# One block of a pooling and gated DeltaNet mixer on one core: GpSimd's slot order turned, the third modulation matrix and the third weight tile's split moved in the prologue

## The chip, the cores and the metric

One core of one Trainium2 chip. The metric is the device time of one execution in microseconds (us); the times below are the median of several runs. Engines: TensorE (PE, its weight load PEld), VectorE (DVE), ScalarE (ACT), GpSimd (POOL), and the Sync engine's queue (SP), which issues every DMA of this kernel.

## The reference

Cut to what matters (one layer, DEPTH is 1; 2048 prompt rows, and 8 single sample rows that go through the same weights):

```python
mod = silu(c) @ w_ada + b_ada                 # 1024 x 3072: shift, scale, gate
h = rms_norm(x, pre_norm_w) * (1 + scale) + shift
proj = h @ w_in                               # 1024 x 3080
u_a, z_a, qkv, z_b, b_raw, a_raw = split(proj)
y_a = pool_mix(u_a) * silu(z_a)               # causal means over 2, 4, 8, 16 rows, then a 128x128 product a group
q, k, v = causal_conv_silu(qkv), l2-normalized q and k
beta, g = sigmoid(b_raw), -exp(a_log) * softplus(a_raw + dt_bias)
o, S = gdn_chunked(q, k, v, g, beta)          # delta rule in chunks; S = S * decay + kg.T @ v_new
y_b = rms_norm(o, o_norm_w) * silu(z_b)
x = x + gate * rms_norm(concat(y_a, y_b) @ w_out, post_norm_w)
```

## The kernel before

The 2048 rows are done in four blocks (`it` 0 to 3) of 512. A block goes through 32 weight tiles: 24 of the input projection (`tile`, 8 k steps each) and 8 of the output projection (`out_tile`). Every product is made of three matmuls, high part times high part, high times low, low times high (L2096 to L2098, L2133 to L2135), so a weight tile exists as two halves of words: ScalarE casts the raw weights to the high part (`halves_hi`, L890), GpSimd subtracts it from the raw ones for the low part (`halves_lo`, L1872; in the prologue VectorE, `first_lo`, does so for tiles 0 and 1). Each of them works in two instructions of half a tile. This is done in block 0 only, two tiles ahead of the product; the Sync queue stores the split tile (`kept_w`), and later blocks load it back. The raw halves go through three buffers: the load of half n is issued when the split of half n - 3 is done. ScalarE and GpSimd are in-order, so a cast that waits for its load holds all that is queued behind it, and so does a GpSimd half.

Ahead of block 0 stands a prologue. `modulate(j, e)` multiplies half e of w_ada's piece j (L2012); VectorE copies the result (L1145, `row_copy`), `turn_rows(j)` turns it on TensorE (L2021), and VectorE makes shift and scale of four row tiles from two pieces (`first_factors`, L1162, L1165). `front_pe(m)` transposes row tile m of x (L1997), ScalarE applies shift and scale (`first_h`, L898), VectorE makes hi and lo (`first_halves`, L1172, L1124). `first_tiles` interleaves this with the first k steps of weight tiles 0 and 1 and the gate products (L2105, L2106). The bank of row tile 7's transpose is free when row tile 4's high part is made.

In a block the first 12 tiles run with VectorE's convolution (L1227, L1230), the decay sums (L2286 to L2289, which need gg, L1626), and, from tile 8 on, the substitution that inverts the 32 x 32 blocks (L1316, L1319). Then follow 27 slots, `for slot, (c, p, sc, q, parts) in enumerate(PLAN)`, the same list on every engine. A slot holds some k steps of tiles 12 to 23 (`parts`, 8 for a tile), a step of chunk c's inverse, and a step q of the scan over chunk sc. What GpSimd does in slots:

- sdec (L1943), the state times its decay, in the slots with q = 0 (5, 10, 15, 20); it is read in q = 2, four slots later (L1759)
- the power of the output norm (`on`, L1946) in slots 10, 15, 20, 25; odb in slot 4 (L1951)
- `front_rx` (L1848, L1850) in slot 15, not in the last block: the norm of the next block's rows, which waits for four squares on ScalarE (L846) and lets VectorE multiply these rows (L1120)
- `u_tile`, the pooling windows, in slots 4, 7, 9 and 15 (L1891 to L1915), 1 to 4 additions each; VectorE's pooled (L1684) waits for them in slots 7, 9, 13 and 18
- in block 0 `split_lo`, two halves of a weight tile, in slots 0, 1, 4, 7, 10, 13, 15, 18, 21 and 24

VectorE is in-order too: behind pooled in slot 18 stand wb (L1706), mt (L1293), the gating products (L1350, L1572), and TensorE needs these for its work in slot 19 (L2146), the state product (ve, ktok) among it.

Of the kernel before, what the change touches and what calls it, by code (L numbers as in the profile page):

```python
# [23 lines left out]
ALU = mybir.AluOpType  # L24
# [12 lines left out]
NQ = 12  # L37
# [4 lines left out]
NW = 32  # L42
# [19 lines left out]
WS = 3  # L62
# [237 lines left out]
def layer_kernel(nc, a):  # L300
    ctx = ExitStack()
    with ctx:
# [210 lines left out]
        def bc(col, n=C):  # L513

            return col.unsqueeze(2).to_broadcast([P, H, n])
# [348 lines left out]
        def _(act):  # L864
# [17 lines left out]
            def halves_hi(t, halves=range(2)):  # L882

                for e in halves:
                    n = 2 * t + e
                    act.wait_ge(raw_in[n % WR], 16 * (n // WR + 1))
                    if e == 0 and t >= WS:
                        act.wait_ge(*proj(0, t - WS))
                        act.wait_ge(*kept_done(t - WS))
                    nc.scalar.activation(wsl[:, t % WS, 0, e * (KT // 2):(e + 1) * (KT // 2)], wraw[:, n % WR], ACT.Copy  # L890
                                         ).then_inc(w_hi, 1)
# [14 lines left out]
            for hf in range(2):  # L906
                if hf:
                    halves_hi(1, range(1, 2))
                act.wait_ge(s_half, 3 * (hf + 1))
                for m in range(4 * hf, 4 * hf + 4):  # L910
                    first_h(m)
            def split_hi(it, t):

                if it == 0 and t + WS - 1 < NW:
                    halves_hi(t + WS - 1)

            def tile(it, t):
# [925 lines left out]
        def front_rx(pool, it):  # L1843
            pool.wait_ge(*xsq(it, 3))
            if it is not PROLOGUE:
                pool.wait_ge(*xn(it, -1))
            held(pool)
            nc.gpsimd.tensor_scalar(rx0[:], ssx[:], 1.0 / DM, EPS, ALU.mult, ALU.add).then_inc(rx_0.sem, 1)  # L1848
            pool.wait_ge(*rx_0(it, 0))
            nc.gpsimd.tensor_tensor(rx[:], rx0[:], mhalf[:, 0:4], ALU.pow).then_inc(rx_f.sem, 1)  # L1850

        @block.gpsimd
        def _(pool):
# [21 lines left out]
            def split_lo(it, t):  # L1875

                if it == 0 and t + WS - 1 < NW:
                    halves_lo(t + WS - 1)
# [43 lines left out]
            def block_of(it, last=False):  # L1922
                enter(it)
                for t in range(NQ):
                    split_lo(it, t)
                pool.wait_ge(*ss_ev(it, H - 1))
                pool.wait_ge(*sk_f(it, -1))
                held(pool)
                nc.gpsimd.tensor_scalar(sk0[:], ssb[:, 0:4].rearrange("p h c -> p c h"), EPS, None, ALU.add).then_inc(sk_0.sem, 1)
                pool.wait_ge(*sk_0(it, 0))  # L1930
                pool.wait_ge(*rv_f(it, -1))
                nc.gpsimd.tensor_tensor(sk[:].rearrange("p c h -> p (c h)"), sk0[:].rearrange("p c h -> p (c h)"), half[:], ALU.pow).then_inc(sk_f.sem, 1)
                for slot, (c, p, sc, q, parts) in enumerate(PLAN):
                    norm, step_ = norm_step(slot)
                    for n in parts:
                        if n <= PARTS and n % 8 == 0:
                            split_lo(it, NQ + n // 8)
                    if sc is not None and q == 0:
                        pool.wait_ge(*g_eg(it, 0))
                        pool.wait_ge(*s_f(it, sc - 1))  # L1940
                        if it == 0 and sc == 0:
                            pool.wait_ge(s_gate, 2)
                        nc.gpsimd.tensor_tensor(sdec[:], st[:], bc(eg[:, 1, sc]), ALU.mult).then_inc(sdec_f.sem, 1)  # L1943
                    if norm is not None and step_ == 1:
                        pool.wait_ge(*o_n(it, norm))
                        nc.gpsimd.tensor_tensor(on[:], on0[:], mhalf[:, 0:H], ALU.pow).then_inc(o_rt.sem, 1)  # L1946
                    if slot == QT_SLOT + 2:
                        pool.wait_ge(*o_n(it, -1))
                        pool.wait_ge(*qt_f(it, 0))
                        held(pool)  # L1950
                        nc.gpsimd.tensor_scalar(odb[:], ssb[:, 4:8].rearrange("p h c -> p c h"), EPS, EPS * P, ALU.add, ALU.mult).then_inc(odb_0.sem, 1)  # L1951
                    if slot == FRONT + 1 and not last:
                        front_rx(pool, it)
                    for n in parts:
                        if n % 8 == 7 and tile_kind(NQ + n // 8)[0] == "u":
                            u_tile(it, NQ + n // 8)

                    if last and slot == 0:
                        pool.wait_ge(*yx_f(it, 0))
                        nc.gpsimd.memset(km[:], 0.0).then_inc(*step("pool", "clear"))  # L1960
                    if last and slot == SAMPLE_SLOT["root"]:
                        pool.wait_ge(*silu(it, NQ - 1))
                        nc.gpsimd.memset(spw[:], -0.5).then_inc(*step("pool", "half"))
                        pool.wait_ge(*done("dve", "sst1"))
                        pool.wait_ge(*done("pool", "half"))
                        nc.gpsimd.tensor_tensor(rk[:, 1].rearrange("p h s -> p (h s)"), sst[:, 0:4].rearrange("p h s -> p (h s)"),
                                                spw[:], ALU.pow).then_inc(*step("pool", "rk"))
                    if last and slot == SAMPLE_SLOT["mean"]:
                        pool.wait_ge(*done("dve", "ms2"))
                        nc.gpsimd.tensor_tensor(rk[:, 1].rearrange("p h s -> p (h s)"), rk[:, 0].rearrange("p h s -> p (h s)"),  # L1970
                                                spw[:], ALU.pow).then_inc(*step("pool", "rstd"))
                for m in range(1, 7 if last else 8):
                    split_lo(it, OUT + m)
                if not last:
                    split_lo(it, NW)
                if last:
                    pool.wait_ge(*done("act", "y_sq"))
                    nc.gpsimd.tensor_scalar(s8[:, 5:6], s8[:, 4:5], 1.0 / DM, EPS, ALU.mult, ALU.add).then_inc(*step("pool", "ry0"))
                    pool.wait_ge(*done("pool", "ry0"))
                    nc.gpsimd.tensor_tensor(s8[:, 6:7], s8[:, 5:6], mhalf[0:NS, 0:1], ALU.pow).then_inc(*step("pool", "ry"))  # L1980
                pool.wait_ge(*ry_0(it, 0))
                pool.wait_ge(*yr_f(it, -1))
                nc.gpsimd.tensor_tensor(ry[:], ry0[:], mhalf[:, 0:4], ALU.pow).then_inc(ry_f.sem, 1)
                pool.wait_ge(*win_f(it, NG - 1))
                held(pool)
                nc.gpsimd.memset(ftab[:], 1.0).then_inc(ftab_f.sem, 1)
# [6 lines left out]
        def front_pe(pe, it, m):  # L1993

            bank_free(pe, it, "xf", m, (xn, 3))
            for t in range(4):
                last = nc.tensor.transpose(bank("xf", m)[:, t * P:(t + 1) * P], xb[:, t, m * P:(m + 1) * P], ident[:])  # L1997
            last.then_inc(job["xf"].sem, 1)

        @block.tensor  # L2000
        def _(pe):
# [33 lines left out]
            turn_rows(1)  # L2035
            modulate(2, 0)
            front_pe(pe, PROLOGUE, 3)

            def gate_rows_of(j):

# [14 lines left out]

            def first_tiles():

                for k in range(4):
                    for t in range(2):
                        tile(0, t, k)  # L2060
                    if k == 1:
                        modulate(2, 1)
                turn_rows(2)
                modulate(3, 0)
                for m in range(4, 7):
                    front_pe(pe, PROLOGUE, m)
                modulate(3, 1)
                pe.wait_ge(s_pre, 3)
                bank_free(pe, 0, "gates")
                gates(0, range(4))  # L2070
                turn_rows(3)
                front_pe(pe, PROLOGUE, 7)
                for k in range(4, KT):
                    tile(0, 0, k)
                    gates(0, range(k, k + 1))
                for k in range(4, KT):
                    tile(0, 1, k)
                pe.wait_ge(*done("dve", "xn"))
                for k in range(KT):
                    last = nc.tensor.transpose(row_bank[:, k * NS:(k + 1) * NS], xrow[:, k * P:(k + 1) * P], ident[0:NS, 0:NS])  # L2080
                last.then_inc(*step("pe", "hs"))
# [419 lines left out]
```

## Time and profile before

| what | value |
|---|---|
| median of 3 runs | 1079.4 us (1078.67 to 1079.97) |
| profiled execution, its own time | 1077.95 us |
| its span, first to last instruction | 1076.1 us |
| TensorE busy | 1032.4 us (96%) |
| VectorE, ScalarE, GpSimd busy | 654.2, 362.6, 219.1 us |
| mean granted TensorE clock | 0.990 |

Of each engine the profile tells when it works, and for idle time what ended it. The chain of work that ended last is on TensorE for 64% of the span. Blocks 1 and 2 repeat each other in the trace to within some tens of ns, block 0 has the splits besides, and block 3 the eight sample rows.

### The profile page before, as it was taken

What the parts mean: (1) busy time and instruction counts of PE and PEld (TensorE: products, weight loads), DVE (VectorE), ACT (ScalarE), POOL (GpSimd) and SP (SyncE); (2) the same over time, 40 slices, a digit from 0 to 9 for tenths busy, and PEclk for the clock granted to TensorE, in tenths of its full rate; (3) what the DMA queues carried; (4) which work ended last, traced back from release to release, by engine and by line L of the source; (5) the groups of instructions that cost most, each with busy time, mean ns of one, the idle gap of its engine ahead of it and who ended that gap; (6) DMA issues with size and microseconds to landing.
All of it is one profiled execution on the core that took longest, in us unless ns stands there. A gap on an engine that the chain in (4) does not pass through costs nothing.

```text
span 1076.1 us, 16927 instructions
## 1 busy us (share of the span) xinstructions
PE 1032.4 (96%) x6321; PEld 819.1 (76%) x6321; DVE 654.2 (61%) x1386; ACT 362.6 (34%) x721; POOL 219.1 (20%) x222
## 2 busy tenths in 40 slices
PE   4999989989999999999999999999999999999995
PEld 2578667867878788888878787888878888788774
DVE  2479897646346795565256794565255776456644
ACT  5266322243624621142425511143325621122211
POOL 0044445455400101331000002240000100443000
PEclk9999999989999999999999999999999999999998
DMA  9597666533866553324647554224664343222265
GB/s 341 209 345 278 208 237 235 181 118 118 293 208 251 216 189 125 119 79 140 251 156 273 188 181 143 79 89 166 240 258 184 128 151 132 85 81 103 91 237 180
DMA packets 45076, 196.04 MB, mean 182 GB/s; under 512 B 8970, under 2 KB 9738, under 8 KB 27460
## 3 DMA queue, kind: packets, MB, share of 16 engines
q1 hardware_dynamic: 44996, 194.97, 50.1%
q8 instruction: 51, 0.84, 0.3%
q14 instruction: 29, 0.24, 0.1%
HBM read 150.14 MB, written 44.81 MB: 181 GB/s over the span
## 4 chain that ended last, share of the span: by engine, by line
PE 64%; POOL 2%; DVE 2%; issue 2%; DVEq 0%; ACT 0%; POOLq 0%; ACTq 0%
PE acc L2096 12%; PE acc L2098 11%; PE acc L2097 11%; PE ring L2146 7%; PE acc L2133 2%; PE ring L2133 2%; PE ring L2134 2%; PE ring L2135 2%; PE acc L2135 2%; PE acc L2134 2%; PE ring L2163 1%; PE ring L2172 1%; PE ring L2173 1%; POOL win L1909 1%; PE ring L2294 1%
## 5 line engine op out<-in xcount | busy, mean ns | idle before, releaser
L2096 PE MATMUL acc<-hhi,wsl 128*128 128x512 f32 x768 | 316.6, 412 | 5.0 <-DVE y L1350 4.7
L2098 PE MATMUL acc<-hhi,wsl 128*128 128x512 f32 x768 | 300.6, 391 | 0.0
L2097 PE MATMUL acc<-hlo,wsl 128*128 128x512 f32 x768 | 300.4, 391 | 0.0
L2096 PEld LDWEIGHTS acc<-hhi,wsl 128*128 128x128 f32 x768 | 145.3, 189 | 41.0 <-issue 7.2
L2098 PEld LDWEIGHTS acc<-hhi,wsl 128*128 128x128 f32 x768 | 144.7, 188 | 31.9
L2097 PEld LDWEIGHTS acc<-hlo,wsl 128*128 128x128 f32 x768 | 145.4, 189 | 26.8 <-issue 1.4
L1230 DVE SCALAR_TENSOR_TENSOR cacc<-raw,cw,cacc 128x512 f32<-128x512 f32 x144 | 113.9, 791 | 5.1
L1872 POOL TENSOR_TENSOR wsl<-wraw,wsl 128x512 fp32r<-128x512 f32 x60 | 82.4, 1390 | 131.2 <-ACT wsl L890 131.2
L922 ACT ACTIVATE raw<-acc 128x512 f32<-128x512 f32 x48 | 28.7, 597 | 142.9 <-PE acc L2098 142.6
L1124 DVE TENSOR_TENSOR hlo<-htmp,hhi 128x512 fp32r<-128x512 f32 x32 | 22.2, 693 | 61.9 <-ACT hhi L860 61.6
L1227 DVE TENSOR_SCALAR cacc<-raw,cw 128x512 f32<-128x512 f32 x48 | 25.8, 537 | 49.8 <-ACT raw L922 47.0
L2133 PE MATMUL acc<-wsl,yhi 128*128 128x512 f32 x128 | 52.6, 411 | 1.7 <-DVE y L1350 1.6
L1072 ACT ACTIVATE junk<-ao 128x128 bf16<-128x128 f32 x64 | 19.9, 310 | 97.6 <-DVE ao L1756 96.1
L2135 PE MATMUL acc<-wsl,yhi 128*128 128x512 f32 x128 | 50.1, 392 | 0.0
L2133 PE MATMUL ring<-wsl,yhi 128*128 128x512 f32 x128 | 50.1, 391 | 0.0
L2135 PE MATMUL ring<-wsl,yhi 128*128 128x512 f32 x128 | 50.0, 390 | 0.0
L2134 PE MATMUL acc<-wsl,ylo 128*128 128x512 f32 x128 | 50.0, 390 | 0.0
L2134 PE MATMUL ring<-wsl,ylo 128*128 128x512 f32 x128 | 49.8, 389 | 0.0
L890 ACT ACTIVATE wsl<-wraw 128x512 fp32r<-128x512 f32 x64 | 37.8, 623 | 25.6 <-DMA wraw<-in_w 24.8
L973 ACT ACTIVATE cq<-cacc 128x512 f32<-128x512 f32 x48 | 30.2, 628 | 42.7 <-DVE cacc L1230 42.3
L930 ACT ACTIVATE tmpa<-acc 128x512 f32<-128x512 f32 x32 | 19.1, 596 | 65.9 <-PE acc L2098 65.5
L1319 DVE TENSOR_TENSOR xt<-xt,stmp 128x126 f32<-128x126 f32 (+22 forms) x124 | 38.6, 312 | 4.3
(319 smaller groups left out, 1702.5 us busy)
## 6 DMA issues: line engine op xcount, KB each, us to landing
wsl<-kept_w SPq DMA_DIRECT2D x96, 1024.0 KB, 4.8
kept_w<-wsl SPq DMA_DIRECT2D x32, 1024.0 KB, 6.1
wraw<-in_w SPq DMA_DIRECT2D x64, 256.0 KB, 4.1
xb<-in_x SPq DMA_DIRECT2D x16, 512.0 KB, 5.8
wada<-in_w_ada SPq DMA_DIRECT2D x8, 1024.0 KB, 11.2
xres<-in_x SPq DMA_DIRECT2D x16, 512.0 KB, 5.7
out_y<-ytok SPq DMA_DIRECT2D x16, 512.0 KB, 8.1
wada<-in_w_ada SPq DMA_DIRECT2D x16, 256.0 KB, 5.1
```

The source lines that it names most:

```text
L890: nc.scalar.activation(wsl[:, t % WS, 0, e * (KT // 2):(e + 1) * (KT // 2)], wraw[:, n % WR], ACT.Copy).then_inc(w_hi, 1)
L973: nc.scalar.activation(cq[:, t], cacc[:, t % 2], ACT.Silu).then_inc(silu.sem, 1)
L1230: nc.vector.scalar_tensor_tensor(out=cacc[:, t % 2], in0=r[:, j:j + BT], scalar=cw[:, t, j:j + 1], in1=cacc[:, t % 2], op0=ALU.mult, op1=A ...
L1319: nc.vector.tensor_tensor(xt[:, 0:m, m // 2:], xt[:, 0:m, m // 2:], t, ALU.subtract).then_inc(sub_f.sem, 1)
L1872: nc.gpsimd.tensor_tensor(wsl[:, t % WS, 1, ks], wraw[:, n % WR], wsl[:, t % WS, 0, ks].bitcast(F32), ALU.subtract).then_inc(w_lo, 1)
L2096: nc.tensor.matmul(acc[t % 2][:], w[:, 0, k], hi[:, k], start=(k == 0), stop=False)
L2097: nc.tensor.matmul(acc[t % 2][:], w[:, 0, k], lo[:, k], start=False, stop=False)
L2098: last = nc.tensor.matmul(acc[t % 2][:], w[:, 1, k], hi[:, k], start=False, stop=(k == KT - 1))
L2133: nc.tensor.matmul(o, yhi[:, k, cols], w_hi_k, start=(k == 0), stop=False)
L2134: nc.tensor.matmul(o, ylo[:, k, cols], w_hi_k, start=False, stop=False)
L2135: last = nc.tensor.matmul(o, yhi[:, k, cols], w_lo_k, start=False, stop=(k == KT - 1))
L2146: last = nc.tensor.matmul(bank(kind, i)[rows, h * n:(h + 1) * n], left(h), right(h), start=True, stop=True)
```

## The change

Four edits. On GpSimd, in each slot, sdec moves from the front to behind odb and `front_rx` (ahead of the pooling window), and the two halves of the weight tile move behind everything but the sample rows' work. On TensorE in the prologue the second half of w_ada's piece 2 is multiplied right behind its first half and row tile 3, ahead of all k steps, and `first_tiles` is ordered anew: the turn of piece 2 and both halves of piece 3 come between the k steps, row tiles 4 to 6 behind them, and the turn of piece 3 behind the first gate pair rather than the fourth. On ScalarE the casts of weight tile 2 are done in the prologue, ahead of the activations of row tiles 4 to 7, rather than ahead of tile 0's evacuation.

```diff
@@ ScalarE
                 if hf:
                     halves_hi(1, range(1, 2))
+                    halves_hi(2)
@@
-                if it == 0 and t + WS - 1 < NW:
+                if it == 0 and t and t + WS - 1 < NW:
                     halves_hi(t + WS - 1)
@@ GpSimd
                     norm, step_ = norm_step(slot)
-                    for n in parts:
-                        if n <= PARTS and n % 8 == 0:
-                            split_lo(it, NQ + n // 8)
-                    if sc is not None and q == 0:
-                        pool.wait_ge(*g_eg(it, 0))
-                        pool.wait_ge(*s_f(it, sc - 1))
-                        if it == 0 and sc == 0:
-                            pool.wait_ge(s_gate, 2)
-                        nc.gpsimd.tensor_tensor(sdec[:], st[:], bc(eg[:, 1, sc]), ALU.mult).then_inc(sdec_f.sem, 1)
                     if norm is not None and step_ == 1:
...
                     if slot == FRONT + 1 and not last:
                         front_rx(pool, it)
+                    if sc is not None and q == 0:
+                        pool.wait_ge(*g_eg(it, 0))
+                        pool.wait_ge(*s_f(it, sc - 1))
+                        if it == 0 and sc == 0:
+                            pool.wait_ge(s_gate, 2)
+                        nc.gpsimd.tensor_tensor(sdec[:], st[:], bc(eg[:, 1, sc]), ALU.mult).then_inc(sdec_f.sem, 1)
                     for n in parts:
                         if n % 8 == 7 and tile_kind(NQ + n // 8)[0] == "u":
                             u_tile(it, NQ + n // 8)
+                    for n in parts:
+                        if n <= PARTS and n % 8 == 0:
+                            split_lo(it, NQ + n // 8)
@@ TensorE
             modulate(2, 0)
             front_pe(pe, PROLOGUE, 3)
+            modulate(2, 1)
@@ first_tiles
-                for k in range(4):
+                for k in range(2):
                     for t in range(2):
                         tile(0, t, k)
-                    if k == 1:
-                        modulate(2, 1)
                 turn_rows(2)
                 modulate(3, 0)
+                for t in range(2):
+                    tile(0, t, 2)
+                modulate(3, 1)
                 for m in range(4, 7):
                     front_pe(pe, PROLOGUE, m)
-                modulate(3, 1)
+                for t in range(2):
+                    tile(0, t, 3)
                 pe.wait_ge(s_pre, 3)
                 bank_free(pe, 0, "gates")
-                gates(0, range(4))
+                gates(0, range(1))
                 turn_rows(3)
+                gates(0, range(1, 4))
                 front_pe(pe, PROLOGUE, 7)
```

## Rows read from the trace of the kernel before

**Rows 1.** The page's part 1: busy us, share of the span, instructions.
```profile
PE 1032.4 (96%) x6321; PEld 819.1 (76%) x6321; DVE 654.2 (61%) x1386; ACT 362.6 (34%) x721; POOL 219.1 (20%) x222
```

**Rows 2.** Waits of TensorE in the whole span: us in total, times, longest us.
```profile
PE acc L2096 <- DVE y L1350: 4.7, 2, 3.1
PE ring L2286 <- DVE gg L1626: 1.1, 1, 1.1
```

**Rows 3.** Timeline, prologue: start us, us, engine, line, operation [idle before, releaser].
```profile
36.73 0.50 PE L2096 MATMUL acc<-hhi,wsl 128*128 128x512 f32 x1 [0.24 <-DVE hlo L1124]
42.40 1.90 PE L2012 MATMUL ring<-wada,cpad 128*32 128x512 f32 x8
46.08 0.96 PE L2021 MATMUL ring<-fold,pooled 96*128 96x9 f32 x8
49.02 0.63 PE L1997 MATMUL ring<-ident,xb 128*128 128x128 f32 x4 [1.99 <-DVE hhi L1172]
...
44.34 0.69 DVE L1145 COPY pooled<-ring 96x512 f32<-96x512 f32 x1 [7.02 <-PE ring L2012]
...
47.63 1.45 ACT L898 ACTIVATE htmp<-ring,mod,amul 128x512 f32<-128x512 f32 x2 [10.54 <-DVE amul L1165]
```

**Rows 4.** Loads of w_ada: issued at 14.90 (first row), 15.65 to 16.78 (second).
```profile
DMA to landing us min/median/max: 13.7/13.7/13.7
...
DMA to landing us min/median/max: 15.5/16.7/18.0
```

**Rows 5.** Timeline of ScalarE and VectorE ahead of the decay sums.
```profile
65.25 0.64 ACT L890 ACTIVATE wsl<-wraw 128x512 fp32r<-128x512 f32 x1 [0.58 <-DMA wraw<-in_w]
...
66.40 1.17 DVE L1227 TENSOR_SCALAR cacc<-raw,cw 128x512 f32<-128x512 f32 x1 [1.97 <-ACT raw L922]
```

**Rows 6.** Timeline of block 0, slots 15 to 19, by engine.
```profile
221.43 2.53 POOL L1872 TENSOR_TENSOR wsl<-wraw,wsl 128x512 fp32r<-128x512 f32 x2 [12.57 <-ACT wsl L890]
227.75 0.61 POOL L1891 COPY ubuf<-uhist 128x15 f32<-128x15 f32 x1
...
219.79 0.15 DVE L1768 SCALAR_TENSOR_TENSOR on<-oss,odb 128x4 f32<-128x4 f32 x1
234.00 1.74 DVE L1684 SCALAR_TENSOR_TENSOR pooled<-win,ubuf 128x512 f32<-128x512 f32 x1 [5.03 <-POOL win L1915]
...
219.20 1.06 ACT L846 ACTIVATE junk<-xb 128x1024 bf16<-128x1024 f32 x1
226.23 1.14 ACT L890 ACTIVATE wsl<-wraw 128x512 fp32r<-128x512 f32 x2
...
236.34 1.08 PE L2146 MATMUL ring<-yv,wb 64*64 64x64 f32 x8 [4.86 <-DVE wb L1706]
239.84 2.05 PE L2146 MATMUL ring<-ve,ktok 128*128 128x128 f32 x8 [0.42 <-DVE y L1572]
241.54 0.73 PE L2096 MATMUL acc<-hhi,wsl 128*128 128x512 f32 x1
```

**Rows 7.** The page's part 6, loads of raw halves: count, KB each, median us to landing.
```profile
wraw<-in_w SPq DMA_DIRECT2D x64, 256.0 KB, 4.1
```

**Rows 8.** Stretches of TensorE: us, busy (x), granted clock, DMA share, GB/s.
```profile
48.00:50.00 2.00, 0.88 (x5) 1.00 0.00 0
...
236.00:242.20 6.20, 5.44 (x26) 0.51 0.68 254
```

**Rows 9.** Timeline of block 1, slots 14 to 19, by engine.
```profile
462.11 1.09 POOL L1943 TENSOR_TENSOR sdec<-st,eg 128x512 f32<-128x512 f32 x1 [13.09 <-DVE st L1759]
469.63 0.20 POOL L1891 COPY ubuf<-uhist 128x15 f32<-128x15 f32 x1
...
475.91 0.69 DVE L1684 SCALAR_TENSOR_TENSOR pooled<-win,ubuf 128x512 f32<-128x512 f32 x1
...
480.71 1.13 PE L2146 MATMUL ring<-ve,ktok 128*128 128x128 f32 x8 [0.28 <-DVE y L1572]
```

**Rows 10.** Timeline of VectorE in block 3, slot 18.
```profile
981.05 0.43 DVE L1706 COPY wb<-ring 64x256 f32<-64x256 f32 x1 [0.96 <-PE ring L2146]
```

## The prediction, made before the result was known

> **What bounds the kernel now.** I read the page's busy shares first: TensorE is busy in 1032.4 us of a span of 1076.1 [rows 1]. Its matmul work isn't changed, so only its waits, the order ahead of them and its clock can give time. Then I read the waits of TensorE: the two waits of 4.7 us in all on the gating product (L1350) fall in the stretch where VectorE does convolution and substitution [rows 2]; nothing in the change shortens that. The rest I looked up one by one in the timelines. In the prologue a wait of 1.99 stands before the transpose of the eighth row tile [rows 3]; one of about 1.1 stands before the decay sums [rows 2]; one of 4.86 stands in block 0 in slots 18 and 19 [rows 6], with TensorE's clock at half after it [rows 8]. In blocks 1 and 2 the same place waits only 0.28 [rows 9], and that small number matters: nothing there has slack.
>
> **Prologue, third w_ada matrix.** Its second half moves ahead of the row tiles, its evacuation comes some 3 us earlier, and both halves of the fourth matrix are done before the transposes of rows 4 to 6 and the fourth k step. Do the loads allow it? The third matrix's second half, issued at 14.90, landed 13.7 later, at 28.6; it would now be read at about 29.7, behind the transpose of row tile 3. The fourth landed 18.0 after an issue near 16.2, at 34.2, and would be read near 39 [rows 4]. Neither waits. The fourth matrix's second half ended at 44.3 before [rows 3]. Now the three transposes (1.5) and the two tiles' fourth k step (1.5, six matmuls at 0.23) come after it, and the wait of 0.24 inside goes: it ends near 41.1, is copied (0.69, [rows 3]) and is ready by 42. turn_rows(3) no longer has to pass three of the four pairs of gate products. The four filled 44.3 to 46.08, so three are 1.35. With the 0.24 that is 1.6: turn_rows(3) starts at 44.5 and not at 46.08. From its start to the eighth transpose runs a fixed chain (turn, factors, ScalarE's activation, VectorE's cast) of 49.02 - 46.08 = 2.94. So the eighth transpose starts near 47.4, and TensorE gains 1.6. Bounds: 1.0, if one more product slips ahead, and 2.0, the whole wait.
>
> **Third weight tile split in the prologue.** ScalarE's two casts (1.14) move into its idle time of 10.54 before 47.63, GpSimd's two halves follow there [rows 3]. Their raw halves were loaded already. Cost zero; without that cover it would be 1.14 ahead of the fifth activation, on the chain above. What it releases: the Sync queue, which waited on those GpSimd halves before it issued the next raw halves. Tile 2's evacuation on ScalarE stood behind a cast that waited for such a load at 65.25, and VectorE's convolution of tile 2 idled 1.97 on it until 66.40 [rows 5]; the decay sums' wait of 1.1 [rows 2] hangs on the same chain (convolution, sample rows, gg). With the queue released 1.6 earlier and the raw halves not held by GpSimd, I take the evacuation 2.5 earlier against TensorE's 1.6, so 0.9 of the 1.1 goes. Bounds 0 and 1.1.
>
> **Block 0, slot order.** In slot 15 GpSimd's queue was: two halves (start 221.43, 2.53 in all), sdec, the norm's power, the front's two, then the last pooling window at 227.75. From the end of the halves to 227.75 it is 3.8. What the small ones need was there earlier: VectorE's sum at 219.94, ScalarE's last square at 220.4 [rows 6]. With the halves last, the power starts at about 220.0 and the window at 220.0 + 3.8 = 223.8, 3.9 to 4.1 earlier. VectorE idled 5.03 for that window before 234.00, so its next chain, on which TensorE's 4.86 and 0.42 waits hang, moves by 4.1. I charge 0.6 back: the halves now run behind the window, while VectorE catches up; pooled took 1.74 beside a pair of halves [rows 6] and 0.69 without [rows 9], and the next front multiply would meet the third half. TensorE's state product then starts near 236.3 and not at 239.84. It took 1.70 until 241.54 at a clock of 0.51 [rows 6, 8]; at full clock it is 0.85, and 0.35 more is saved until 242.2. Sum 4.1 - 0.6 + 1.2 = 4.7. Bounds: 3.0, if the clock falls all the same and another half is met, and 5.7. Does the clock hold? After the wait of 1.99 at 47.0 it stood at 1.00, after 4.86 at 0.51 [rows 8]; the waits left here are about 0.5 and 2.0 with work between.
>
> Stated apart: the Trainium skill (SBUF — State Buffer, section Who interferes with whom) says that a GpSimd instruction that reads SBUF and a VectorE one with two SBUF inputs block each other for a whole instruction. That speaks against the change, since it puts the halves where VectorE is late; the 1.74 agrees [rows 6].
>
> What is queued behind the delayed halves: the raw halves' loads, and behind those ScalarE's in-order casts. Tile 23's halves now end near 232 and not at 223.96. Tile 24's second raw half is issued near 231, lands 4.1 later [rows 7], and ScalarE, which cast that pair at 226.23 [rows 6], stands until about 235.6. Its next work, the squares of chunk 2, needs the VectorE sum that comes at 235.5 or later. So it just fits, at a price of nothing; in the other slots the next casts come later than the loads. TensorE reads tile 24 only in the output projection.
>
> **Blocks 1 to 3, slot order.** The halves don't exist there, but sdec moved. In slot 15 it ran at 462.11, long before the power; the window's first copy followed at 469.63 [rows 9]. Now sdec stands between the front and the window and costs 1.04 to 1.09 of its own [rows 9] with nothing to hide it: GpSimd is the late engine. VectorE took the window at 475.91 at once, and TensorE waited 0.28 on that chain [rows 9]. So the window, VectorE's chain and TensorE are late by 1.05 in block 1 and again in block 2: +2.1. Bounds 0 (if its collisions with VectorE shrink as much) and 3. In block 3 there is no front multiply; VectorE idled 0.96 for TensorE after the window [rows 10], which hides it. sdec itself is needed four slots later. The norm's power, now ahead of sdec in slots 10 and 20, has no waiting reader on the path: nothing.
>
> **Sum.** -1.6 - 0.9 - 4.7 + 2.1 = -5.1. The profiled execution took 1077.95 (its span 1076.1 and 1.85 around it), so 1072.9; it lies 1.4 under the median of 1079.4. Against the median: **1074.3**.
>
> **Rivals.**
> - Prologue gains swallowed. From 72 to 153 VectorE sets the pace (the two waits on L1350, [rows 2]); if its collisions with GpSimd or late loads take back the 2.5, the time is 1079.4 - 4.7 + 2.1 = 1076.8. Against it: all engines shift together.
> - sdec hidden after all in blocks 1 and 2: 1079.4 - 7.2 = 1072.2. Against it: the 0.28.
> - Casts held. If the load of tile 24's raw half takes 8 us, ScalarE is free only near 239.5 and the slot gain goes: 1079.4 - 2.5 + 2.1 = 1079.0. For it: loads in a crowd are slow; against it: 4.1 in the middle.
> - Collisions at full length, the rule above as a mechanism of this kernel: the front multiply in block 0 waits a whole half (1.27, [rows 6]) and not 0.6: 1075.0.
> - The other sign: the clock. If a wait of 1.3 in slot 19 of blocks 1 and 2 drops it as the 4.86 did, each fall costs what 236 to 242.2 lost, 6.2 x 0.49 = 3.0, and some 3.3 with its edges; block 0 keeps its fall too, so its gain is 3.5. Sum -2.5 - 3.5 + 2 x (1.05 + 3.3) = +2.7: 1082.1. It turns the sign by more than noise only above 3.1 per fall. Against it: 1.99 dropped nothing [rows 8].
> - The moves do nothing that shows, since each freed wait is met by the next: 1079.4.
>
> **Chances.** Forecast 0.45, its own range 1072.3 to 1076.3; prologue swallowed 0.14; sdec hidden 0.10; casts held 0.12; full collisions 0.05; clock 0.07; nothing 0.07. About 0.2% (2.2 us) is what a measurement can tell from no change: faster means under 1077.2, slower over 1081.6. The first, the third, the fifth and two thirds of the second are faster: 0.70; the casts, the nothing and the rest 0.21; slower 0.09 with a tail of the others. The range of 8 in 10 takes 1070.8 (all upper bounds but one) to 1079.2 (casts held).
>
> **What would show it.** The eighth transpose near 47.4 with a wait of about 0.6 before it; the wait before the decay sums under 0.3; in slot 15 of block 0 the window's copy right behind sdec near 221 (223.8 less what is gained before) and TensorE's 4.86 under 1; the clock in slot 19 at 1.00; in blocks 1 and 2 sdec between the front and the window, and TensorE's 0.28 grown to 1.3. The prediction is wrong if the waits on L1350 grow by what the prologue gave, if ScalarE's casts of tile 24 hold squares, or if the 0.28 stays.

## The result, and the profile after

| what | before | after |
|---|---|---|
| median of 13 runs each | 1079.97 us (1078.12 to 1083.87) | 1075.99 us (1072.48 to 1080.16) |
| ratio, 95% interval | | 0.9956 [0.9941, 0.9971] |
| profiled execution: span | 1076.1 us | 1074.1 us |
| its mean granted TensorE clock | 0.990 | 0.989 |

Faster by 0.44%, which is 4.7 us (1080 x 0.0044); the interval reaches from 3.1 to 6.4 us, and the two medians are 4.0 apart. Against the 1079.4 of the three first runs the forecast of 1074.3 is a ratio of 0.9953. The two profiled executions, though, are only 2.0 us apart. Both numbers are right, and most of the gap is accounted for below: each execution has its own falls of TensorE's clock.

Busy time did not change, as it must. These are the engines' busy us, share and instructions of the changed kernel (against [rows 1]):
```profile
PE 1032.9 (96%) x6321; PEld 818.8 (76%) x6321; DVE 655.4 (61%) x1386; ACT 362.5 (34%) x721; POOL 217.3 (20%) x222
```
The waits of TensorE after the change (us in total, times, longest). Lines moved by up to 5: L1350 of before is L1351, L2286 is L2291, L2146 is L2151, L1706 is L1707.
```profile
PE acc L2101 <- DVE y L1351: 4.8, 2, 3.1
PE ring L2151 <- DVE y L1573: 4.7, 3, 2.2
```
The gating product still waits 4.8 in all, and the decay sums 0.88, against 4.7 and 1.1 [rows 2]. The wait for wb (4.86 before) is 0.52; the wait of the state product for y (L1573) is now 4.7 in three pieces, 2.19, 1.25 and 1.25.

Prologue, timeline of TensorE, VectorE and ScalarE after the change (against [rows 3, 5]):
```profile
39.23 1.90 PE L2013 MATMUL ring<-wada,cpad 128*32 128x512 f32 x8
44.30 0.96 PE L2022 MATMUL ring<-fold,pooled 96*128 96x9 f32 x8
47.24 0.63 PE L1998 MATMUL ring<-ident,xb 128*128 128x128 f32 x4 [0.58 <-DVE hhi L1173]
69.37 0.42 PE L2291 MATMUL ring<-upper,gg 128*48 128x128 f32 x2 [0.88 <-DVE gg L1627]
...
41.18 0.69 DVE L1146 COPY pooled<-ring 96x512 f32<-96x512 f32 x1 [6.62 <-PE ring L2013]
64.47 1.14 DVE L1228 TENSOR_SCALAR cacc<-raw,cw 128x512 f32<-128x512 f32 x1 [2.10 <-ACT raw L923]
65.64 2.33 DVE L1231 SCALAR_TENSOR_TENSOR cacc<-raw,cw,cacc 128x512 f32<-128x512 f32 x3
...
63.31 0.63 ACT L890 ACTIVATE wsl<-wraw 128x512 fp32r<-128x512 f32 x1 [0.71 <-DMA wraw<-in_w]
```
The fourth w_ada matrix ends at 41.13 (39.23 + 1.90), its evacuation stands at 41.18, and the turn starts at 44.30: forecast 41.1 and 44.5. The eighth transpose starts at 47.24 with a wait of 0.58: forecast 47.4 and 0.6. But the raw load that ScalarE's cast waits for ends at 63.31 where it ended at 65.25, 1.94 earlier and not 2.5; VectorE still idles 2.10 ahead of the convolution at 64.47, and the decay sums still wait 0.88.

Block 0, slots 15 to 19, by engine (against [rows 6]):
```profile
219.35 1.01 POOL L1938 TENSOR_TENSOR on<-on,mhalf 128x4 f32<-128x4 f32 x1 [11.17 <-DVE on L1769]
221.69 1.04 POOL L1951 TENSOR_TENSOR sdec<-st,eg 128x512 f32<-128x512 f32 x1
222.68 0.20 POOL L1892 COPY ubuf<-uhist 128x15 f32<-128x15 f32 x1
228.87 4.20 POOL L1873 TENSOR_TENSOR wsl<-wraw,wsl 128x512 fp32r<-128x512 f32 x3
...
225.95 1.54 DVE L1121 TENSOR_SCALAR xb<-xb,rx 128x1024 f32<-128x1024 f32 x1
228.95 1.76 DVE L1685 SCALAR_TENSOR_TENSOR pooled<-win,ubuf 128x512 f32<-128x512 f32 x1 [1.46 <-POOL win L1916]
232.46 1.16 DVE L1121 TENSOR_SCALAR xb<-xb,rx 128x1024 f32<-128x1024 f32 x1
...
232.67 0.63 ACT L890 ACTIVATE wsl<-wraw 128x512 fp32r<-128x512 f32 x1 [6.50 <-DMA wraw<-in_w]
236.04 0.31 ACT L1073 ACTIVATE junk<-ao 128x128 bf16<-128x128 f32 x1 [2.73 <-DVE ao L1757]
...
231.31 0.65 PE L2151 MATMUL ring<-yv,wb 64*64 64x64 f32 x8 [0.52 <-DVE wb L1707]
235.23 1.72 PE L2151 MATMUL ring<-ve,ktok 128*128 128x128 f32 x8 [2.19 <-DVE y L1573]
```
GpSimd does power, front and sdec, and copies the window's head at 222.68, 5.07 before the 227.75 of [rows 6]. The halves come last (228.87, three at 1.40 each) and meet VectorE: pooled takes 1.76, much as before (1.74), and one front multiply 1.16 where it took 0.74. The first multiply (1.54, 0.75 before) now runs beside the window's own passes. ScalarE's late cast at 232.67 is out of the way before the squares.

Three stretches after the change: us, busy (x) of PE, PEld, DVE, ACT and POOL, granted clock, DMA share, GB/s (against [rows 8]):
```profile
72.00:74.00 2.00, 2.00 (x6) 1.58 (x5) 1.80 (x6) 1.73 (x4) 0.51 (x1) 0.50 0.92 253
235.00:237.00 2.00, 1.77 (x9) 1.80 (x10) 1.01 (x4) 0.90 (x5) 0.00 (x0) 0.65 0.97 339
237.00:240.00 3.00, 3.00 (x11) 2.34 (x11) 1.34 (x2) 1.23 (x5) 0.00 (x0) 0.67 1.03 397
```
The clock is at half (1.2 GHz) from 72 to 74, and changes between half and full (mean 0.65 to 0.67) in the stretch of the state product. Before, it stood at full around 72:
```profile
72.00:76.00 4.00, 4.00 (x24) 3.51 (x24) 3.40 (x8) 3.31 (x5) 2.36 (x3) 1.00 0.94 345
```

Block 1, GpSimd and TensorE (against [rows 9]):
```profile
463.16 1.01 POOL L1938 TENSOR_TENSOR on<-on,mhalf 128x4 f32<-128x4 f32 x1 [17.78 <-DVE on L1769]
465.50 1.04 POOL L1951 TENSOR_TENSOR sdec<-st,eg 128x512 f32<-128x512 f32 x1
466.49 0.20 POOL L1892 COPY ubuf<-uhist 128x15 f32<-128x15 f32 x1
...
477.55 1.13 PE L2151 MATMUL ring<-ve,ktok 128*128 128x128 f32 x8 [1.25 <-DVE y L1573]
```
sdec stands between the front and the window, and TensorE's wait grew from 0.28 to 1.25.

### The profile page after: what moved, and what is told of

Its sections match the earlier page's. It is cut to its first block, busy times and chain, and to the rows that moved or that the text cites. A ratio compares the mean times of both kernels' runs of the same rounds, so it can differ in the third digit from the quotient of the medians.

```text
span 1074.1 us, 16927 instructions
## 1 busy us (share of the span) xinstructions
PE 1032.9 (96%) x6321; PEld 818.8 (76%) x6321; DVE 655.4 (61%) x1386; ACT 362.5 (34%) x721; POOL 217.3 (20%) x222
## 4 chain that ended last, share of the span: by engine, by line
PE 64%; POOL 2%; DVE 2%; issue 2%; DVEq 0%; ACT 0%; POOLq 0%; ACTq 0%
PE acc L2101 12%; PE acc L2103 11%; PE acc L2102 11%; PE ring L2151 7%; PE acc L2138 2%; PE ring L2138 2%; PE ring L2139 2%; PE ring L2140 2%; PE acc L2140 2%; PE acc L2139 2%; PE ring L2168 1%; PE ring L2177 1%; POOL win L1910 1%; PE ring L2178 1%; PE ring L2299 1%
## 5 line engine op out<-in xcount | busy, mean ns | idle before, releaser
L1938 POOL TENSOR_TENSOR on<-on,mhalf 128x4 f32<-128x4 f32 x16 | 23.3, 1458 | 159.8 <-DVE on L1769 159.8
```

## The experiments

All were run in five rounds beside the kernel before. The table cuts one execution of each in three at points that TensorE passes in every kernel: the second wait of the gating product (153.38 before), the wait at the first product of the output projection in block 0 (259.23 before), and the last wait, for xv in block 3 (935.60 before). The first column is the time of the first point, the others what lies between.

| kernel | ratio, 95% | to gating | block 0 | to xv, block 3 |
|---|---|---|---|---|
| before | | 153.38 | 105.85 | 676.37 |
| changed kernel | 0.9956 [0.9941, 0.9971] | 153.03 | 102.12 | 678.37 |
| pro_only | 0.9970 [0.9953, 0.9987] | 151.07 | 106.18 | 676.49 |
| w3_only | 0.9973 [0.9958, 0.9987] | 151.84 | 106.11 | 676.48 |
| split2_only | 1.0004 [0.9987, 1.0022] | 154.07 | 105.91 | 676.30 |
| slots_only | 0.9974 [0.9957, 0.9992] | 158.53 | 102.00 | 678.51 |
| sdec_only | 1.0006 [0.9987, 1.0024] | 157.97 | 106.86 | 678.67 |
| sdec_first | 0.9901 [0.9876, 0.9926] | 153.99 | 99.28 | 676.42 |
| before_fill | 1.0008 [0.9990, 1.0027] | 154.07 | 104.76 | 676.49 |
| fill_gc | 0.9895 [0.9877, 0.9913] | 151.77 | 99.61 | 676.37 |
| xn_late | 0.9892 [0.9868, 0.9915] | 151.63 | 97.97 | 675.57 |
| xn_fill | 0.9884 [0.9861, 0.9907] | 153.34 | 98.07 | 675.28 |
| evac_first | 0.9972 [0.9956, 0.9988] | 151.58 | 101.96 | 678.39 |
| evac_xn | 0.9892 [0.9868, 0.9915] | 155.11 | 97.99 | 675.49 |

The last two columns repeat to some tenths among kernels with the same slot order; the first one doesn't. It spreads over 4 to 5 us among kernels with the same prologue order, which is why the prologue is judged by ratios and single waits. A third measure is used beside them: the span times the mean granted clock, averaged over the runs of a kernel. It is an estimate of the time that would be left with the clock always at full (the clock is given to 0.001, so one run's product is good to some 0.5 us), and it serves only where no work is put into idle time.

**pro_only: the prologue edits alone.** The slot order of before, with the other hunks of the change.

> Only the prologue edits; GpSimd's slots in the order of before. Theory A (each part pays at its place): eighth transpose 1.8 us earlier, decay sums 2.0 earlier, and the shift of 2.0 still there at the end: ratio 0.998. Theory B (the prologue gain is swallowed, as the trace of the changed kernel shows between 72 and 79, where the granted clock fell to half and 1.6 was lost): ratio 1.000. Theory C (the clock's fall after the prologue belongs to single executions and not to the kernel): the profiled shift at 114 us is either 2.0 or 0.4 by whether the clock falls near 72, and the times spread with the granted clock.

Ratio 0.9970: 3.2 us (1081 x 0.0030), not swallowed. The two waits of the gating product are 1.61 and 3.15, as before (1.58 and 3.10). The clock did not fall near 72 in this trace, and it is 2.31 us ahead at 114: the first of Theory C's two cases.

**slots_only: the slot order alone.** The hunk of GpSimd's loop, nothing else.

> Only GpSimd's slot order turned; prologue as before. Theory A: block 0 gives 4.3 less about 0.6 of clock (3.7 as the trace of the changed kernel has it), blocks 1 and 2 cost 1.06 each: net -1.6 to -2.5, ratio 0.998. Theory B (all of the measured gain of 0.44% is the slots'): net -4.7, ratio 0.9956.

Ratio 0.9974, 2.8 us. In its trace block 0 is 3.85 shorter and the rest 2.14 longer, a net 1.7 as Theory A has it; the interval (0.9 to 4.6 us) leaves little room for Theory B's 4.7. The two ratios multiply to 0.9944, within the interval of the whole.

**w3_only and split2_only: the prologue in halves.** The first has TensorE's order alone, the second the casts alone:
```
# split2_only, on ScalarE
                 if hf:
                     halves_hi(1, range(1, 2))
+                    halves_hi(2)
...
-                if it == 0 and t + WS - 1 < NW:
+                if it == 0 and t and t + WS - 1 < NW:
```

> The kernel before with TensorE's prologue reorder alone (third w_ada matrix whole ahead of the row tiles, one pair of gate products ahead of the turn of rows instead of four); the third weight tile is cast where it was. Theory A, the reorder alone makes the prologue's gain: the wait of 1.99 before the eighth transpose falls to 0.6, the decay sums start 1.8 to 2.3 us earlier, and the ratio is 0.9983 (span times mean granted clock lower by 1.8 than the 1066.6 of the kernel before). Theory B, the earlier cast is needed too, since ScalarE's evacuation of tile 2 stands behind a cast that waits for a raw load: the eighth transpose is earlier by 1.8, but the wait before the decay sums (1.1) grows to 2 or 3, and the ratio is 0.9995 to 1.0.

> The kernel before with the third weight tile's casts moved into ScalarE's idle time of the prologue, nothing else. Theory A (the prediction's second term, by which the Sync queue is released earlier and the decay sums' wait of 1.1 goes by 0.9): the wait is 0.2, all later work is 0.9 earlier, ratio 0.9992. Theory B (the term is nil, as the trace after shows 0.88 and the prologue edits alone 1.13 before the decay sums): the wait stays at 1.1 to 1.5 and the ratio is 1.000. Both leave the wait of 1.99 before the eighth transpose as it is. A difference of 0.0008 lies inside the interval, so the wait in the profile decides.

TensorE in w3_only:
```profile
47.36 0.63 PE L1997 MATMUL ring<-ident,xb 128*128 128x128 f32 x4 [0.58 <-DVE hhi L1172]
69.78 0.42 PE L2290 MATMUL ring<-upper,gg 128*48 128x128 f32 x2 [1.20 <-DVE gg L1626]
```
and in split2_only:
```profile
49.90 0.63 PE L1998 MATMUL ring<-ident,xb 128*128 128x128 f32 x4 [1.98 <-DVE hhi L1173]
71.98 0.42 PE L2287 MATMUL ring<-upper,gg 128*48 128x128 f32 x2 [0.88 <-DVE gg L1627]
```
TensorE's reorder takes the eighth transpose's wait to 0.58 and has the whole gain (0.9973); its span times clock is 1.7 under that of the kernel before, as Theory A has it (1.8). The casts leave 1.98 at the transpose and 0.88 at the decay sums, where 1.10 stood, and their ratio is 1.0004: 0.2 in one trace, and nothing that the ratio can show.

**sdec_only: only sdec moved behind the front, the halves where they were.** 
```
-                    if sc is not None and q == 0:      # ahead of the norm's power
...
                     if slot == FRONT + 1 and not last:
                         front_rx(pool, it)
+                    if sc is not None and q == 0:
...
```

> The kernel before with sdec alone moved behind the front, the weight halves still first. Theory A: blocks 1 and 2 lose 1.05 each; in block 0 sdec already ran before the window, so its move costs nothing: +2.1, ratio 1.002. Rival: the two blocks do not lose anything: ratio 1.000.

TensorE's state product in block 1:
```profile
487.54 1.13 PE L2146 MATMUL ring<-ve,ktok 128*128 128x128 f32 x8 [1.27 <-DVE y L1572]
```
The 0.28 is 1.27, at full clock, and the trace is 2.3 longer over blocks 1 to 3. It is also 1.0 longer in block 0, where nothing was expected: one wait there is 0.70 and not 0.28 (at 188.90, 183.80 before), the 4.86 is 5.09, and the clock stays at half for 2.9 us behind the start of the state product, not 2.2. The ratio, 1.0006 with an end at 1.0024, can't tell 0 from +2.6 us. Span times clock can: 1069.0 against 1066.6, so 2.4 more of work and waits. The medians show less because the clock fell less in these runs (mean 0.989 against 0.988).

**sdec_first: the changed kernel with sdec put back at the front of the slot, halves last.**

> The changed kernel with sdec put back to the front of each slot; the weight halves stay last. Theory A: sdec behind the front costs 1.05 in each of blocks 0, 1 and 2, all on the path, so this is 3.1 us faster than the changed kernel and 7.8 faster than before: ratio 0.9928; waits of TensorE before the state product 0.3 in blocks 1 and 2, and about 1.2 (was 2.2) in block 0. Rival: sdec's place costs nothing, VectorE's chain sets the wait: ratio 0.9956, waits of 1.25 as in the changed kernel.

TensorE's state product in blocks 0 and 1:
```profile
234.96 1.13 PE L2151 MATMUL ring<-ve,ktok 128*128 128x128 f32 x8 [1.77 <-DVE y L1573]
474.77 1.13 PE L2151 MATMUL ring<-ve,ktok 128*128 128x128 f32 x8 [0.28 <-DVE y L1573]
```
The 0.28 is back. The gain, 0.9901, is larger than Theory A's 0.9928, which lies just outside the interval. The traces say what else changed: against the changed kernel it is 1.95 shorter over blocks 1 to 3, and 2.84 in block 0, where sdec had stood ahead of the window too (1.0) and where the clock now holds: the wait is 1.77, not 2.19, and the state product takes 1.13, not 1.72. Over the runs the span times clock is 2.1 lower than for the changed kernel, and the mean clock 0.992 against 0.990.

**before_fill: spare products in the wait of 4.86.** Their result is overwritten.
```
                             else:
+                                if it == 0 and slot == 19:
+                                    bank_free(pe, it, "yy", i)
+                                    for _ in range(5):
+                                        nc.tensor.matmul(bank("yy", i)[:], ident[:], poolw[:].rearrange("p g c -> p (g c)"), start=True, stop=True)
                                 four(it, "yy", i, ...
```

> The kernel before with five spare 128x512 products on TensorE in slot 19 of block 0 while it waits 4.86 for the pooling window's chain (their result is overwritten); nothing is earlier on any other engine. Theory A, the clock's fall after the wait is a cost of its own, as the prediction's term of 1.2 for block 0 has it: with TensorE busy the clock stays at 1.00 from 236 to 242, the state product takes 1.1 instead of 2.05, and later work is 1.2 to 3.0 earlier: ratio 0.9972 to 0.9989. Theory B, the products behind the wait hang on VectorE's chain, so the clock costs nothing there: the clock is 1.00, later work is earlier by under 0.3, ratio 0.9998 to 1.0005.

TensorE, and its stretch:
```profile
232.00 4.45 PE L2368 MATMUL ring<-poolw,ident 128*128 128x512 f32 x10
237.04 0.65 PE L2146 MATMUL ring<-yv,wb 64*64 64x64 f32 x8 [0.58 <-DVE wb L1706]
240.54 1.13 PE L2146 MATMUL ring<-ve,ktok 128*128 128x128 f32 x8 [1.77 <-DVE y L1572]
```
```profile
236.00:240.00 4.00, 2.19 (x18) 1.50 (x16) 3.82 (x7) 0.00 (x0) 1.56 (x1) 1.00 0.55 168
```
The clock is 1.00 where it was at half, the state product takes 1.13 and not 2.05, and block 0 is 1.09 shorter. So in the trace the fall costs 1.1, near the 1.2 of the forecast. The ratio doesn't confirm it (1.0008, its lower end at -1.1 us).

**fill_gc: spare gate products ahead of the decay sums.** sdec_first with
```
-                        bank_free(pe, it, "gc", 0, (g_g, 0))
+                        bank_free(pe, it, "gc", 0)
+                        if it == 0:
+                            for k in range(4):
+                                nc.tensor.matmul(bank("gc")[0:16, :], wg2[:, k], hhi[:, k], start=True, stop=True)
+                        pe.wait_ge(*g_g(it, 0))
```

> The version with sdec at the front of the slot and the halves last, and with four spare gate products on TensorE in block 0 while it waits for gg ahead of the decay sums (their result is overwritten; TensorE does 0.9 to 1.7 us of work where it stood for 1.99). Theory A, the clock's fall after that wait (granted 0.50 from 72 to 74, 0.61 over 72 to 76, some 1.6 us lost) follows from the wait: with TensorE busy the clock stays at 1.00 there, and where the fall came in some of the executions only, the median falls by 0.8 to 1.6: ratio 0.9886 to 0.9894 against 0.9901. Theory B, the fall has nothing to do with this wait (it came after a wait of 0.88 in one trace, stayed away after 1.13 in another): a fall near 72 is still there and the ratio is 0.990 to 0.991.

Its stretches at the decay sums:
```profile
68.00:72.00 4.00, 3.98 (x25) 2.71 (x24) 2.81 (x13) 3.96 (x7) 2.37 (x2) 1.00 1.00 375
72.00:76.00 4.00, 4.00 (x19) 3.31 (x18) 3.77 (x7) 1.96 (x4) 1.42 (x2) 1.00 0.94 257
```
The clock held, and in this execution at 152 to 160 too, behind the second wait of the gating product; in the other thirteen traces it fell there. Mean granted clock over the runs is 0.994 against 0.992 for sdec_first; the ratio of 0.9895 against 0.9901 is the right way but inside the intervals.

**xn_late: the front's multiplies two slots later.** sdec_first with `XN_FROM = FRONT + 5` for `FRONT + 3`.

> The version with sdec at the front of the slot and the halves last, and with the front's multiplies on VectorE two slots later (from slot FRONT + 5 instead of FRONT + 3). Theory A, what is left of block 0's wait before the state product (1.77 in that version) is VectorE's chain behind the window, lengthened by two front multiplies that meet the halves (1.76 and 1.18 instead of 0.75 each): without them in slots 17 and 18 the chain is 1.2 shorter, the wait falls to about 0.6, and the wait of 0.28 in blocks 1 and 2 goes: ratio 0.989 against the 0.9901 of that version. Theory B, the multiplies only move to a place where their readers wait (the transposes of the next block's front): the wait falls, a new one of about as much stands at the next block's start, ratio 0.990 to 0.992.

VectorE and TensorE in block 0:
```profile
226.11 1.74 DVE L1685 SCALAR_TENSOR_TENSOR pooled<-win,ubuf 128x512 f32<-128x512 f32 x1 [1.46 <-POOL win L1916]
230.40 0.75 DVE L1573 SCALAR_TENSOR_TENSOR y<-ring,vec,y 128x512 f32<-128x512 f32 x1
...
231.30 1.13 PE L2151 MATMUL ring<-ve,ktok 128*128 128x128 f32 x8 [0.33 <-DVE y L1573]
```
The chain from pooled's start to y's (L1573) is 4.29 and was 5.38 in the changed kernel; TensorE waits 0.33, and the 0.28 of blocks 1 and 2 is gone. Block 0 is 1.31 shorter than in sdec_first and the rest 0.85: Theory A. At 0.9892, some 12 us under the kernel before, it beats both kernels.

**xn_fill: xn_late with the spare products of fill_gc.**

> sdec at the front of the slot, halves last, the front's multiplies two slots later, and the spare gate products ahead of the decay sums. The two gains, 0.9892 for the multiplies and the clock kept after the decay sums' wait, add if they are apart: Theory A 0.988 (0.9885 to 0.9875), with the clock at 1.00 from 68 to 76 where the version without the products showed 0.75 and 0.83. Theory B, another fall takes that one's place (the wait of 3.1 on the gating product at 152): 0.989.

0.9884, median 1067.94 us: the lowest of all, though inside the interval of xn_late. The clock was 1.00 from 68 to 76, and fell at 152 (0.61 from 152 to 156). That is no fall that takes another one's place, as Theory B has it: the clock falls behind this wait in thirteen of the fourteen traces, with and without a fall near 72. The ratio is as Theory A has it; the intervals can't separate the two.

**evac_first and evac_xn: the evacuation of tile 2 ahead of the casts that wait for a load.** On the changed kernel and on xn_late:
```
                 for t in range(NQ):
-                    split_hi(it, t)
+                    if not (it == 0 and t == 2):
+                        split_hi(it, t)
...
                     tile(it, t)
+                    if it == 0 and t == 2:
+                        split_hi(it, t)
```

> The changed kernel with one order turned on ScalarE: in block 0 at tile 2 the evacuation stands ahead of the two casts of the weight half that waits for its raw load (0.71 there), where the casts stood ahead of it. Theory A, the prediction's missed step: the wait before the decay sums (0.88 after the change, forecast 0.2) hangs on this load through the evacuation, not on GpSimd's halves, so the evacuation and VectorE's convolution of tile 2 (idle 2.10 ahead of it) come 1.2 to 1.9 earlier, the wait falls under 0.3, and the ratio is 0.9945 to 0.9950 against 0.9956. Theory B, the wait moves into what stands behind the casts (GpSimd's halves, the raw loads and tile 4's products), and the ratio is 0.9956 to 0.997.

> The best version so far (sdec at the front of the slot, halves last, the front's multiplies two slots later) with the evacuation of tile 2 ahead of the casts on ScalarE. Theory A: 1.0 less, 0.988 to 0.9885, since the wait before the decay sums goes and with it its clock fall. Theory B, as for the changed kernel with that edit: no change, 0.989 to 0.9905.

evac_first, VectorE, GpSimd and TensorE ahead of the decay sums:
```profile
61.65 0.49 DVE L1231 TENSOR_SCALAR cacc<-raw,cw 128x512 f32<-128x512 f32 x1 [0.24 <-ACT raw L923]
62.17 4.38 DVE L1234 SCALAR_TENSOR_TENSOR cacc<-raw,cw,cacc 128x512 f32<-128x512 f32 x3
...
62.22 3.00 POOL L1876 TENSOR_TENSOR wsl<-wraw,wsl 128x512 fp32r<-128x512 f32 x2 [4.15 <-ACT wsl L890]
...
67.95 0.42 PE L2294 MATMUL ring<-upper,gg 128*48 128x128 f32 x2 [0.70 <-DVE gg L1630]
```
VectorE's idle time fell from 2.10 to 0.24, as Theory A says, and yet TensorE waits 0.70. The convolution now runs beside the halves: its last three passes take 4.38, against 2.33 in the changed kernel (65.64). What the load gave back, the collision took nearly whole. Neither ratio is better (0.9972 and 0.9892 against 0.9956 and 0.9892).

In evac_xn the wait was 2.45, and in sdec_first, whose prologue is that of the changed kernel, 1.99. One small operation makes this difference. These are gg in the changed kernel, then gg and GpSimd in sdec_first:
```profile
69.10 0.21 DVE L1627 TENSOR_TENSOR gg<-gsp,vec 128x48 f32<-128x48 f32 x1
...
69.03 1.25 DVE L1627 TENSOR_TENSOR gg<-gsp,vec 128x48 f32<-128x48 f32 x1
68.94 2.49 POOL L1873 TENSOR_TENSOR wsl<-wraw,wsl 128x512 fp32r<-128x512 f32 x2 [3.69 <-ACT wsl L890]
```
Where gg starts just behind a weight half it takes 1.21 to 1.31 and not 0.21; it does so in five traces (sdec_first, slots_only, sdec_only, xn_fill, evac_xn). Without spare products TensorE waits 1.36 to 2.45 in those, and 0.64 to 1.20 in the others.

## Why the prediction came out right, and which of its steps did not

The total holds, -5.1 forecast and -4.7 by the ratio, but in part by luck. Two terms were too large, the decay sums by 0.7 and block 0 by 1.0, and a gain that the prediction does not have, some 1.7 from a clock that falls less often, made up for them to within 0.4.

- **Third w_ada matrix, -1.6: right in its mechanism.** Every time of the working is met within 0.2: 41.1 (41.13), 44.5 (44.30), 47.4 (47.24), wait 0.6 (0.58). The ratios give more, 2.9 for w3_only and 3.2 for pro_only; span times clock, 1.7 and 1.8 lower, gives the forecast size, so the surplus goes with the clock. In the five traces with the old prologue order, the clock fell after this wait of 1.99 in two (slots_only 0.80 and 0.77 over 48 to 56, sdec_only 0.76 and 0.81); in the nine with the new order, where 0.58 is left, in none. The prediction read "after the wait of 1.99 it stood at 1.00" from one execution and leaned on it twice.
- **Decay sums, -0.9: the step that failed outright.** "I take the evacuation 2.5 earlier against TensorE's 1.6": it came 1.94 earlier, TensorE 1.78, and the wait went from 1.10 to 0.88. The load for which the cast ahead of the evacuation waits is not one that the moved halves release. Its issue and its time to landing, before and after:
```profile
56.69 0.85 SPq L705 DMA_DIRECT2D wraw<-in_w  x1
DMA to landing us min/median/max: 8.5/8.5/8.5
...
54.93 0.33 SPq L705 DMA_DIRECT2D wraw<-in_w  x1
DMA to landing us min/median/max: 8.4/8.4/8.4
```
  The two loads ahead of it were issued 4.27 and 2.70 earlier (49.70 for 53.97, 52.85 for 55.55), as the prediction has it. This one waits for the split of a half of tile 3, whose cast stands on ScalarE behind tile 0's evacuation (52.42, 54.18 before), and that waits for TensorE: so it moves with TensorE, by 1.76. It also takes twice the 4.1 of [rows 7]. evac_first shows a second limit behind it, the convolution's collisions with GpSimd. The term is 0.2 in the traces and nothing in split2_only's ratio; whether gg meets a half or not moves the wait by more.
- **Block 0, -4.7: mis-sized, mostly in the clock.** The window is 5.07 earlier, 0.68 of it from ahead, so 4.4 against 4.1. From pooled to the state product it was 5.84 and is 6.28: 0.44 is given back, 0.6 was forecast. Ahead of the state product stand 3.9 (4.61 less 0.68), forecast 3.5. Then "does the clock hold?" was answered wrongly: the wait is 2.19 and the clock 0.65 to 0.67. Behind the start of the state product it is at half for 3.4 us (235.6 to 239.0), where before it was for 2.2 (239.84 to 242.1); so instead of 1.2 more there are 0.5 less (4.08 less 0.68 at the output projection: 3.4). The prediction's lower bound of 3.0 was for this case ("if the clock falls all the same"). Its 1.2 was near the price in the one trace where the clock holds and nothing else is changed: 1.09 in before_fill. Of the 0.68 from ahead, 0.35 stands at the gating product already; most of the rest is a wait of block 0 that the new slot order ends and the prediction did not look at, so that block 0 gives 3.7 in all:
```profile
183.80 0.34 PE L2155 MATMUL ring<-wb,yx 32*32 32x32 f32 x6 [0.28 <-DVE wb L1709]
```
- **Collisions.** The prediction set a rule of the Trainium skill (SBUF — State Buffer, section Who interferes with whom) against the halves behind the window. The trace agrees with it for pooled, which has two inputs in SBUF and took 1.76, but it did so before as well (1.74). The price on the path, 0.44, is the multiply's: it has one such input and took 1.16 for 0.74 beside the halves. Collisions weigh more at the decay sums (4.38 for 2.33 in evac_first, 1.25 for 0.21 at gg), where the prediction did not look.
- **Casts of tile 24: right.** ScalarE casts at 232.67, sooner than forecast, and its next squares wait for VectorE until 236.04.
- **Blocks 1 and 2, +2.1: right.** +0.92 and +1.06 between the waits; 0.28 became 1.25; sdec_only alone has +2.3, sdec_first takes it back (676.42).
- **Rivals.** The prologue was not swallowed (pro_only). sdec was not hidden (1.25). The clock rival fell: after the waits of 1.25 to 1.27 in blocks 1 and 2, eight of them in four traces, it stayed at 1.00.

**Why the traces differ by 2.0 and the ratio by 4.7.** The profiled execution of the changed kernel lost 1.6 between the decay sums (1.96 ahead) and the gating product (0.35 ahead), where its clock fell near 72; in the one before it did not fall there. Of the twelve traces without spare products there, the clock fell at this place in seven: in all four where the wait was 1.36 to 2.45, and in three of the eight where it was 0.64 to 1.20. Of the two with spare products it fell in none. The runs say the same: span times clock lies within 1.9 of 1063.6 in all 13 runs of the changed kernel, while their spans reach from 1070.7 (clock 0.993) to 1078.4 (0.987). Over the runs this product is 1066.6 before, 1064.8 for pro_only, 1065.7 for slots_only and 1063.6 for the changed kernel: by this estimate 3.0 of the gain is work and waits, and the remaining 1.7 a clock that falls less often. What decides whether it falls in one execution, after one and the same wait, stays open.

## What to carry to other kernels

Before an instruction is moved behind another, ask on which engine the path runs at that point: sdec, worth nothing at the front of its slot, cost 1.0 in each of three blocks once it stood between the front and the window, and undoing that half of the change gave about as much again as the change itself (0.9901 against 0.9956). A stall on TensorE of about 2 us can cost the clock behind it in one execution and not in the next, so a term for it needs several executions, and a gain from one trace should be set against the spread of spans. Before a load is called earlier, follow its issue back to the instruction that frees its buffer, and take its own time to landing (8.4 us here) rather than the median of all (4.1). Where a late load is cured, look which engine then runs side by side with the engine that was waiting.

## What the runs showed of the hardware

- In block 0 the granted clock went to half after the wait of 4.86 or 5.09 (five traces of five), and fell after 0.5 and 2.2 with 1.7 us of work between (three of three: changed kernel 0.62 over 236 to 240, slots_only 0.63 over 242 to 246, evac_first 0.58 over 234 to 238). Where the second wait was 1.77 it stayed at 1.00 (three of three).
- With 4.45 us of products whose result is thrown away, before_fill kept the clock at 1.00 where it fell in the five traces without them. With spare products ahead of the decay sums (1.08 us in fill_gc) it held in two traces of two, where without them it fell in seven of twelve: that fits, but two traces don't prove it.
- Beside GpSimd's halves VectorE's three convolution passes took 4.38 and not 2.33 (evac_first against the changed kernel), the first pass 1.14 and not 0.49 (changed kernel against evac_first, where it runs alone), and the small gg, 128x48, 1.25 and not 0.21.
- Loads of one size, 256 KB, landed after 2.3 to 10.0 us in the changed kernel (median 4.5); the one on which the decay sums hang took 8.4.
- Runs of the changed kernel spread over 8 us (1072.48 to 1080.16); span times clock spreads over 3.2, so more than half of it is the clock's.
